# Attention slots of the grouped-query half taken two at a time

### What does this kernel compute?

```python
def token_mixer(h, ...):
    ...
    # (A) grouped-query attention: 8 query heads, 2 key/value heads, head size 64
    qa = axial_rope(rmsnorm(heads(a_q, 8), g_a_q), *ang_a)
    ka = axial_rope(rmsnorm(heads(a_k, 2), g_a_k), *ang_a)
    ya = blocked_attention(qa, ka, va, 64 ** -0.5)
    # (B) latent attention: 8 heads, q and k of size 96, v of size 64
    yb = blocked_attention(qb, kb, vb, 96 ** -0.5)
    # (C) gated linear attention in both directions, 4 heads
    oc = bidir_gla(qc, kc, vc, la_f, la_b)
    ...
def one_block(q_blk):
    s = einsum(q_blk, k) * scale
    p = softmax(s)
    return einsum(p, v)
```

### What was edited?

The plan takes slots 256 to 511 by two. Within such a step come both exponentials, the scores of the next two slots, both sums, and then the table's items of the first slot and of the second. Before, a slot had its exponential, the scores of the next slot, the sum of the slot before, and the table's items. The sum no longer lies one slot behind. The emptying of a block's bank moves from slot 8b + 8 to 8b + 7 in this half. Every `av` now counts up the semaphore `acc` (before, only the last of a block), and the exponential of a slot from 257 on waits for the sum of the slot three before it, which reads the same tile `PT`; waits on `acc` elsewhere are renumbered to match.

```diff
     for blk in range(64):
-        put(8 * blk + 8, "ev", blk)
+        put(8 * blk + (8 if blk < 32 else 7), "ev", blk)
...
-    for s in range(512):
+    for s in range(256):
         yield ("ex", s)
-        if s + 1 < 512:
-            yield ("qk", s + 1)
+        yield ("qk", s + 1)
         if s:
             yield ("av", s - 1)
         for it in table.get(s, ()):
             yield it
-    yield ("av", 511)
+
+    yield ("qk", 257)
+    yield ("av", 255)
+    for s in range(256, 512, 2):
+        for i in range(2):
+            yield ("ex", s + i)
+        if s + 2 < 512:
+            for i in range(2):
+                yield ("qk", s + 2 + i)
+        for i in range(2):
+            yield ("av", s + i)
+        for i in range(2):
+            for it in table.get(s + i, ()):
+                yield it
...
             ins = e.matmul(ps[4][:], v[1], t.PT[sl % 3][:, 512:1024], start=False, stop=(kp == 7))
-            if kp == 7:
-                ins.then_inc(s.acc.h, 1)
+            ins.then_inc(s.acc.h, 1)
...
             e.wait_ge(s.qk.h, s.qk.at(sl, l))
+            if sl >= 257:
+
+                e.wait_ge(s.acc.h, s.acc.at(sl - 3, l))
```

More of the change, by code:

```diff
@@ L242, in make_sems @@
     s.qpj, s.qd, s.vone = ev("qpj", 32), ev("qd", 32), ev("vone", 4)
-    s.qk, s.ex, s.acc, s.ev, s.den, s.rec, s.ya = ev("qk", 512), ev("ex", 512), ev("acc", 64), ev("ev", 64), ev("den", 64), ev("rec", 128), ev("ya", 64)
+    s.qk, s.ex, s.acc, s.ev, s.den, s.rec, s.ya = ev("qk", 512), ev("ex", 512), ev("acc", 512), ev("ev", 64), ev("den", 64), ev("rec", 128), ev("ya", 64)
     s.wAkv, s.wAq, s.ropeA, s.qs = dma("wAkv", 1), dma("wAq", 2), dma("ropeA", 20), dma("qs", 32)
@@ L1121, in mixers_dve @@
                 e.wait_ge(s.ya.h, s.ya.at(blk - 2, l))
-            e.wait_ge(s.acc.h, s.acc.at(blk, l))
+            e.wait_ge(s.acc.h, s.acc.at(8 * blk + 7, l))
             e.tensor_copy(out=nd_of(t, blk)[:], in_=ps[4][:]).then_inc(s.ev.h, 1)
@@ L1413, in mixers_loads @@
     if sl == 192:
-        e.wait_ge(s.acc.h, s.acc.at(23, l))
+        e.wait_ge(s.acc.h, s.acc.at(8 * 23 + 7, l))
         e.wait_ge(s.ya.h, s.ya.at(21, l))
@@ L1609, in merge_pool @@
         if n == 3:
-            e.wait_ge(s.acc.h, s.acc.at(63, l))
+            e.wait_ge(s.acc.h, s.acc.at(511, l))
             e.wait_ge(s.ya.h, s.ya.at(63, l))
@@ L1704, in wout_sp @@
     s, t, dr = K.s, K.t, K.dr
-    e.wait_ge(s.acc.h, s.acc.at(63))
+    e.wait_ge(s.acc.h, s.acc.at(511))
     e.dma_start(out=t.gain1[:], in_=dr["gains"][1]).then_inc(s.gain.h, 16)
@@ L2074, in route_sp @@
     s, t, dr = K.s, K.t, K.dr
-    e.wait_ge(s.acc.h, s.acc.at(63, 1))
+    e.wait_ge(s.acc.h, s.acc.at(511, 1))
     e.dma_start(out=t.gain1[:], in_=dr["gains"][3]).then_inc(s.gain.h, 16)
```

### Where does the old version spend its time?

One profiled execution on the slowest core, in us unless ns is written; L12 is line 12 of the kernel. 1 busy time (PEld: TensorE's weight loads), 2 busy tenths in 40 slices (PEclk: granted clock), 3 DMA queues, 4 the chain that ended last, 5 costly groups with the idle time before them and its releaser, 6 DMA issues. The chain is left out here.

```text
span 4452.6 us, 74044 instructions; the slowest of 8 cores (4413.6 to 4452.6 us)
## 1 busy us (share of the span) xinstructions
PE 4043.3 (91%) x24753; PEld 2222.0 (50%) x24753; DVE 1775.6 (40%) x3320; ACT 1876.5 (42%) x2751; POOL 991.8 (22%) x1087
## 2 busy tenths in 40 slices
PE   5999899999899998998999999959998899999994
PEld 2444443344444444544433344538567576586672
DVE  4666666642332213666666632342112111121134
ACT  3587788842331213677788832321111111111112
POOL 0132333333200000122333333241111111111201
PEclk8999999999999999999999999979999999999997
DMA  5000121132474341001121032527887777888887
GB/s 131 1 14 16 34 51 32 31 66 40 101 180 95 86 90 52 1 14 25 30 47 38 26 64 40 128 49 137 147 151 146 140 140 141 147 155 156 165 183 226
DMA packets 116476, 390.97 MB, mean 88 GB/s; under 512 B 19184, under 2 KB 30960, under 8 KB 97904
## 3 DMA queue, kind: packets, MB, share of 16 engines
q0 software_dynamic: 65008, 275.09, 34.8%
q1 hardware_dynamic: 51072, 110.65, 7.7%
HBM read 576.98 MB, written 49.61 MB: 141 GB/s over the span
## 5 line engine op out<-in xcount | busy, mean ns | idle before, releaser
L979 ACT ACTIVATE PT<-ps 128x1024 bf16<-128x1024 f32 x1024 | 1022.9, 1034 | 281.9 <-PE ps L767 281.7
L2191 PE MATMUL ps<-xgT,wgu_t 128*128 128x256 bf16 (+1 forms) x7168 | 850.1, 283 | 86.9 <-issue 59.3
L2191 PEld LDWEIGHTS ps<-xgT,wgu_t 128*128 128x128 bf16 x7168 | 709.2, 99 | 228.9 <-issue 93.2
L2262 ACT ACTIVATE sge<-ps 128x304 f32<-128x304 f32 x448 | 166.8, 421 | 751.8 <-PE ps L2191 710.6
L2213 PE MATMUL ps<-wdn_t,aT 128*128 128x512 bf16 x2016 | 443.4, 379 | 3.4 <-DVE yst L2303 3.4
L2327 DVE TENSOR_TENSOR aT<-ps,sge 128x304 bf16<-128x304 f32 x448 | 191.9, 469 | 631.8 <-PE ps L2191 611.0
L1553 PE MATMUL ps<-hT,wm_t 128*128 128x512 bf16 x1536 | 362.9, 379 | 0.0
L2213 PEld LDWEIGHTS ps<-wdn_t,aT 128*128 128x128 bf16 x2016 | 195.3, 98 | 233.0 <-issue 7.1
L1745 PE MATMUL ps<-hT,wf_t 128*128 128x512 bf16 x1408 | 304.7, 379 | 0.0
L1580 ACT ACTIVATE sg<-ps,vec 128x512 bf16<-128x512 f32 x192 | 131.7, 687 | 353.7 <-PE ps L1553 352.9
L1553 PEld LDWEIGHTS ps<-hT,wm_t 128*128 128x128 bf16 x1536 | 150.3, 98 | 181.3 <-issue 0.2
(11 more groups left out here) (296 smaller groups left out, 6395.5 us busy)
## 6 DMA issues: line engine op xcount, KB each, us to landing
wgu_t<-wE POOLq DMA_DIRECT2D x112, 1024.0 KB
wdn_t<-wEd POOLq DMA_DIRECT2D x112, 512.0 KB
wf_t<-wF POOLq DMA_DIRECT2D x22, 1024.0 KB, 9.0
ropeAt<-ropeA SPq DMA_DIRECT2D x40, 512.0 KB, 4.1
wm_t<-wM POOLq DMA_DIRECT2D x48, 384.0 KB, 4.8
xrb<-x SPq DMA_DIRECT2D x19, 512.0 KB, 5.7
xra<-x SPq DMA_DIRECT2D x16, 512.0 KB, 9.7
x<-xrb SPq DMA_DIRECT2D x16, 512.0 KB, 6.4
```

The lines of the kernel that those rows point to most:

```text
L979: e.activation(out=t.PT[sl % 3][:], in_=src, func=AF.Exp, scale=scale).then_inc(s.ex.h, 1)
L2191: ins = e.matmul(ps[banks[2 * v + i]][:, 0:b - a], wv[:, v, c, k, :], t.xgT[:, k, a:b], start=(k == 0), stop=(k == 7))
L2262: e.activation(out=t.sge[n % 3][:, 0:HALF], in_=ps[GU_BANKS[ch % 2][i]][:, 0:HALF], func=AF.Silu).then_inc(s.es.h, 1)
```

### How long did it take before?

| | |
|---|---|
| time, median of 3 runs | 4453.44 us (4442.82 to 4489.15) |
| the profiled execution | 4454.21 us, its span 4452.6 us |
| spans of the 8 cores | 4413.6 to 4452.6 us |
| TensorE busy | 4043.3 us (91%) |
| ScalarE busy | 1876.5 us (42%) |
| VectorE busy | 1775.6 us (40%) |
| exponentials of the slots, L979 | x1024, 1022.9 us busy, idle before them 281.7 us for scores (L767) |
| granted TensorE clock, mean | 0.968 |

### Faster or slower?

Run time went up by 5.3%.

| | before | with the change |
|---|---|---|
| time, median of all executions | 4471.3 us | 4704.47 us |
| the executions compared | 4442.82, 4453.44, 4489.15 us | 4688.18, 4688.20, 4688.27, 4720.67 us |
| ratio to before | | 1.0526 (95% interval 1.0436 to 1.0616) |
| profiled execution | 4454.21 us, span 4452.6 | 4720.67 us, span 4719.0 |
| grouped-query stage, layer 0 | 544.7 to 923.5: 378.8 us | 577.9 to 1070.2: 492.3 us |

A forecast was written before the change was run, and what follows sets the result against it. It took ScalarE and TensorE to run nearly full in the grouped-query half. Per 16 slots, 5.4 us of waits less 1.4 us saved on TensorE gave +4.0 us, x 32 = +128 us: 4580 us, range 4505 to 4645.

The forecast's parts named there:

- The mechanism: Grouped-query half: ScalarE idles where an even slot's matmul feeds an odd slot's ScalarE step, three in 16 slots.
- the size of the wait: At the square, the norm's logarithm and the gate's first exponential: ScalarE idles 1.7 to 2.4 us each.
- three times about 1.8 net is 5.4 us: Added ScalarE idle per 16 grouped-query slots: three waits, less the earlier 0.60 (square) and 0.04 us (gate).
- The sum: Each wait added up: 1.24 us of scores and sums, producing matmuls 0.3 to 1.0, hand-over about 0.2.
- The hand-over from the matmul to the square: From TensorE's producing matmul to the ScalarE step that reads it: about 0.2 us in each wait.
- The saving on TensorE: Grouped-query half: pairing halves changes between 64-row and 128-row matmuls, saving 0.09 x 16 = 1.4 us per 16 slots.
- The way to the other side: ScalarE's slack takes the waits, TensorE sets the pace: 46 us saved, 4407 us; faster by over 1%: 0.04.

### Why the prediction had the way right and the size too small

The prediction was slower, 4580 us, and not above 4645; the median came out at 4704, and the executions compared took 4688 to 4721, above that range too. The main cause of the loss is that three ScalarE steps (the square of a projection, the logarithm of its norm, the first exponential of the decay gate) came to stand in the same step of two slots as the matmuls that they read: they idled 123.6 us in the grouped-query stage of layer 1, against 10.5 before, and the stage grew by 116.5 us. Point by point:

- **The mechanism was right.** It said that ScalarE would come to a step that reads a matmul of the same pair of slots, while TensorE does that matmul only behind scores and two sums, of which the last needs the second exponential. Two kernels show that this is the main cause. With the pairing kept and these ScalarE steps moved one slot later, the kernel took 1.0117 of the time before instead of 1.0526, the stage 404 us instead of 494 (378 before), and the idle of ScalarE's readers of matmuls fell from 143 to about 6 us a layer. With the pairing kept and the table's work ahead of the scores and sums, it took 1.0105.
- **The step that failed is the size of the wait**, "three times about 1.8 net is 5.4 us" in 16 slots, from 1.7 to 2.4 us for each. Measured were 3.4 us before the square, 2.1 before the logarithm, which lies inside, and 2.7 before the gate's first exponential: 8.2 together and 7.5 net of what they idled before, or 7.1 per 16 slots, since the three come 15 times in the stage. The sum began at the end of the second exponential with TensorE ready and one score pair to do. The trace shows, before a square, TensorE still at the work of the step before: 1.07 us until the scores start, then both pairs (0.54 us), four sums' matmuls, four transposes and the second half of the projection, 3.82 us in all. The hand-over from the matmul to the square, taken as about 0.2 us, is 0.1 us in the rows of both kernels (691.38 to 691.48 and 711.51 to 711.61).
- **A fourth reader and the clock were not in the sum.** TensorE's new idle stretches took its granted clock from 1.00 to 0.93 in the stage. The matmuls of the gate's running sum took 362 ns each instead of 282, and the ScalarE exponential that reads them idled 19.7 us a layer instead of 2.5, although it stands in the next step of two slots: 1.1 us per 16 slots that the sum did not have. With idle time filled by matmuls that nobody reads, the clock was 0.99, this idle 2.7 us, and the stage 17 us shorter: about a seventh of the loss.
- **The saving on TensorE is not seen in the time.** Credited were 1.4 us per 16 slots for half as many changes between 64-row and 128-row matmuls. The changes did halve: the second score pair starts 0.22 us behind the first (708.85, 709.07), and 0.32 us pass only behind the last. The Trainium skill's page "TensorEngine Tiling (Array Packing)" (Key Properties) says that a change of tiling mode drains the engine. The 0.32 us against 0.22 fit that. But with the three ScalarE steps moved one slot later the stage was still 25 us longer than before, +1.6 us per 16 slots where -1.4 was credited, and the exponentials idled more than before there (57.2 us instead of 43.6), so their 25 us less in the change can't be put down to this saving. What makes up the 25 us that stay stays open; the new counting alone, in the old order, cost nothing (378.0 us), and a fourth tile for the results of the exponentials gave 2 us.
- **The number**: 4.0 us per 16 slots were forecast, 230 / 32 = 7.2 were measured. ScalarE's idle in layer 1 accounts for it, per 16 slots: the three waits +7.1, the fourth reader +1.1, other steps +0.7, the exponentials of the slots -1.6.
- **The way to the other side**, 46 us saved because ScalarE has slack, needed waits that fit into the 58 us that ScalarE idles in a stage; the three waits and the fourth reader's took 143.

### What carries over to other kernels?

When items of a software pipeline are grouped by two, every dependency that was "producer in this slot, reader in the next" becomes one within the step for half of the slots. List the pairs of producer and reader by parity before grouping; where engines work in order, move the reader into the next step, or put the producer ahead of the group's long waits. Price such a wait from where the producing engine really stands, with all of its leftover work, not from the moment at which the reader becomes free, and look for a second term where the producer's new idle lowers its clock.

### What did the runs show of the hardware that was not expected?

Work that nobody needs made the changed kernel faster, 4667 us instead of 4688, which is still slower than the kernel before. With 320 more matmuls a layer in TensorE's idle stretches, layer 1's stage went from 494.5 to 477.7 us, at a granted clock of 0.99 instead of 0.93. In the timeline of the change, matmuls of 512 columns start 0.22 us apart before TensorE stood still for 1.75 and then 0.53 us, and 0.43 us apart after it.
